# The last stage of a mixture-of-experts step: block 0 of the output normalisation goes to ScalarE and GpSimd

### Which function is being tuned?

```python
def rmsnorm(x, gain):
    y = x * lax.rsqrt(jnp.mean(x * x, axis=-1, keepdims=True) + EPS)
    return y * gain

def trunk_layer(x, cond, ...):
    ...
    y = expert_choice_ffn(h, w_router, w_gate, w_up, w_down)   # scatter-adds 16 experts
    x = x + gate2 * rmsnorm(y, post2_gain)
    return x, states
```

### What does the change do?

Block 0's product, scaling and addition leave VectorE. VectorE first inverts block 0's root, then begins with block 1. ScalarE, after the root of block 1, scales block 0 in place by the inverted root. GpSimd multiplies it by the row and adds it to `x1`. SyncE stores block 0 between block 3 and the first half of block 4.

```diff
--- before.py
+++ after.py
@@ -2442,6 +2442,7 @@
         y_landed = [k.sem(f"y_landed{t}") for t in range(TT)]
         rows_in, x1_in, rooted, added, out_done = (k.sem(n) for n in (
             "g2_rows_in", "x1_in", "y_rooted", "y_added", "out_done"))
+        root_inverted, prompt_scaled, prompt_done = (k.sem(n) for n in ("y_root_inverted", "y0_scaled", "y0_done"))
         OUT_PARTS = [(t, slice(0, D)) for t in range(TT - 1)] + [(TT - 1, slice(0, D // 2)), (TT - 1, slice(D // 2, D))]
         gate_bank, up_bank = (k.bank[0], k.bank[2]), (k.bank[1], k.bank[0])
         h_bank = k.bank[4]
@@ -2469,10 +2470,12 @@
                 sp.wait_ge(s["scattered"], 16 * N_EXP)
                 for t in range(TT):
                     sp.dma_start(y_all[:, t, :], k.d_y[t * P:(t + 1) * P, :]).then_inc(y_landed[t], 16)
-                for n, (t, cs) in enumerate(OUT_PARTS):
+                for n, (t, cs) in enumerate(OUT_PARTS[1:]):
                     sp.wait_ge(added, n + 1)
-                    dst = k.o_yp[:, cs] if t == 0 else k.o_ys[(t - 1) * P:t * P, cs]
-                    sp.dma_start(dst, x1[:, t, cs]).then_inc(out_done, 16)
+                    sp.dma_start(k.o_ys[(t - 1) * P:t * P, cs], x1[:, t, cs]).then_inc(out_done, 16)
+                    if n == 2:
+                        sp.wait_ge(prompt_done, 1)
+                        sp.dma_start(k.o_yp, x1[:, 0, :]).then_inc(out_done, 16)
                 sp.wait_ge(out_done, 16 * len(OUT_PARTS))
 
             @block.gpsimd
@@ -2494,6 +2497,13 @@
                     pool.indirect_dma_start(k.d_y[:, :], bass.IndirectOffsetOnAxis(ap=k.idx[:, e:e + 1], axis=0),
                                             ye[e % 2][:], None, compute_op=ALU.add).then_inc(s["scattered"], 16)
                 pool.wait_ge(s["scattered"], 16 * N_EXP)
+                pool.wait_ge(rows_in, 32)
+                pool.wait_ge(x1_in, 16 * TT)
+                pool.wait_ge(prompt_scaled, 1)
+                pool.tensor_tensor(y_all[:, 0, :], y_all[:, 0, :], row[0], ALU.mult)
+                pool.drain()
+                pool.tensor_tensor(x1[:, 0, :], y_all[:, 0, :], x1[:, 0, :], ALU.add)
+                pool.drain().then_inc(prompt_done, 1)
 
             @block.tensor
             def _(pe):
@@ -2628,6 +2638,10 @@
                     act.drain()
                     act.activation(root[:, t:t + 1], ssq[:, t:t + 1], ACT.Sqrt, bias=k.eps, scale=1.0 / D
                                    ).then_inc(rooted, 1)
+                    if t == 1:
+                        act.wait_ge(root_inverted, 1)
+                        act.activation(y_all[:, 0, :], y_all[:, 0, :], ACT.Copy, scale=rstd[:, 0:1]
+                                       ).then_inc(prompt_scaled, 1)
 
             @block.vector
             def _(dve):
@@ -2695,8 +2709,11 @@
                 def gained(t):
                     return y_gained[:, t, :] if t < y_gained.shape[1] else y_all[:, t, :]
 
-                times_gain(0)
-                for t in range(TT):
+                dve.wait_ge(rooted, 1)
+                dve.reciprocal(rstd[:, 0:1], root[:, 0:1])
+                dve.drain().then_inc(root_inverted, 1)
+                times_gain(1)
+                for t in range(1, TT):
                     if t + 1 < TT:
                         times_gain(t + 1)
                     finish(t, [cs for u, cs in OUT_PARTS if u == t])
```

### What did one profiled run look like?

The page is one execution under the profiler, slowest core; times in us unless marked ns, Lnnn a source line. Parts: engine busy times, 40 slices in busy tenths (PEclk is TensorE's granted clock), DMA queues, the critical chain, the costliest instruction groups (busy, mean ns, idle before and its releaser), DMA issues. The chain is left out here.

```text
span 3452.9 us, 48455 instructions
## 1 busy us (share of the span) xinstructions
PE 3283.9 (95%) x19736; PEld 2716.5 (79%) x19736; DVE 2291.0 (66%) x2433; ACT 1765.4 (51%) x2256; POOL 300.6 (9%) x302
## 2 busy tenths in 40 slices
PE   6899999999999999999979999969999999999995
PEld 3799998989999998999869998846666666666663
DVE  2578547656666665455574352678888888888886
ACT  3444322323333223656573233537777777777774
POOL 0000000001100001311212000010000000100000
PEclk9999999999999999999989999979999999999997
DMA  9422333545555553212436333869999999999998
GB/s 397 183 96 92 126 126 127 186 166 173 175 193 179 182 179 110 72 38 74 128 81 214 119 135 133 310 237 357 397 398 394 376 399 396 382 385 398 397 376 319
DMA packets 176362, 794.49 MB, mean 230 GB/s; under 512 B 17460, under 2 KB 70068, under 8 KB 96948
## 3 DMA queue, kind: packets, MB, share of 16 engines
q1 hardware_dynamic: 158180, 699.81, 54.5%
q0 software_dynamic: 17136, 86.91, 7.6%
q10 hardware_dynamic: 864, 5.27, 0.4%
HBM read 729.48 MB, written 62.46 MB: 229 GB/s over the span
## 5 line engine op out<-in xcount | busy, mean ns | idle before, releaser
L2641 DVE TENSOR_TENSOR expert_lo<-expert_ring,first_expert_hi 128x2048 fp32r<-128x2048 f32 x288 | 659.9, 2292 | 112.1 <-ACT first_expert_hi L2578 108.2
L2578 ACT ACTIVATE first_expert_hi<-expert_ring 128x2048 fp32r<-128x2048 f32 x285 | 546.8, 1919 | 175.4 <-PE bank L2525 175.4
L2524 PE MATMUL bank<-expert_lo,xeT_hi 128*80 128x512 f32 x1024 | 402.1, 393 | 0.0
L510 PE MATMUL bank<-h_hi,part_hi 128*128 128x320 f32 x960 | 301.3, 314 | 8.6 <-DVE part_lo_x L942 4.8
L2523 PE MATMUL bank<-first_expert_hi,xeT_hi 128*80 128x512 f32 x768 | 303.3, 395 | 1.2 <-DVE xeT_lo L2646 1.2
L2525 PE MATMUL bank<-first_expert_hi,xeT_lo 128*80 128x512 f32 x768 | 299.4, 390 | 0.0
L510 PE MATMUL bank<-h_lo,part_hi 128*128 128x320 f32 x960 | 298.0, 310 | 0.0
L942 DVE TENSOR_TENSOR part_lo_x<-part_x,part_hi 128x1024 fp32r<-128x1024 f32 x120 | 149.3, 1244 | 152.9 <-ACT part_hi L759 145.8
L2641 DVE TENSOR_TENSOR expert_lo<-expert_ring,expert_hi 128x2048 fp32r<-128x2048 f32 x96 | 219.6, 2287 | 43.5 <-ACT expert_hi L2578 43.5
L759 ACT ACTIVATE part_hi<-part_x 128x1024 fp32r<-128x1024 f32 x120 | 127.3, 1061 | 216.3 <-PE bank L510 189.2
L510 PE MATMUL bank<-s_hi,part_hi 128*128 128x320 f32 x720 | 226.6, 315 | 4.4 <-DVE part_lo_x L942 4.4
(11 more groups left out here) (413 smaller groups left out, 7640.3 us busy)
## 6 DMA issues: line engine op xcount, KB each, us to landing
expert_ring<-d_wgate SPq DMA_DIRECT2D x128, 1024.0 KB, 7.1
expert_ring<-d_wup_e SPq DMA_DIRECT2D x128, 1024.0 KB, 7.9
expert_ring<-d_wdown SPq DMA_DIRECT2D x128, 1024.0 KB, 10.5
mod_slot<-d_wmod SPq DMA_DIRECT2D x56, 1024.0 KB, 6.3
part_b<-d_win SPq DMA_DIRECT2D x90, 512.0 KB, 3.3
front_ring<-d_wmod SPq DMA_DIRECT2D x40, 1024.0 KB, 7.9
front_ring<-d_win SPq DMA_DIRECT2D x29, 1024.0 KB, 4.9
d_proj<-out_rows POOLq DMA_DIRECT2D x86, 320.0 KB, 2.4
```

The source lines that it names most:

```text
L510: mm = pe.matmul(part_bank[j][:, 0:HALF_T], w, a[:, kk, :], start=(kk == 0 and x == 0), stop=(kk == HALF_K - 1 and x == 2))
L2524: pe.matmul(out[0:CAP, :], a_hi, lo, start=False, stop=False)
L2578: act.activation(w_hi[n % NSPLIT][:], w[:, n % NSLOT].rearrange("p (k n) -> p k n", n=HALF), ACT.Copy).then_inc(s["we_high"], 1)
L2641: dve.tensor_tensor(w_lo[n % NSPLIT][:], w[:, n % NSLOT].rearrange("p (k n) -> p k n", n=HALF), w_hi[n % NSPLIT][:].bitcast(F32), ALU.subt ...
```

### How long did it take before?

| | us |
|---|---|
| median of 3 runs | 3455.91 (3454.31 to 3458.4) |
| the profiled execution, its own time | 3454.72 |
| span of the profiled execution | 3452.9 |
| PE busy | 3283.9 (95%) |
| DVE busy | 2291.0 (66%) |
| ACT busy | 1765.4 (51%) |
| POOL busy | 300.6 (9%) |

### What happened to the run time?

New time over old: 1.0028, so close to no change.

| | before | after |
|---|---|---|
| median of 9 runs each, us | 3455.91 (3453.87 to 3458.4) | 3465.63 (3463.19 to 3467.78) |
| the profiled execution, its own time | 3454.72 | 3466.35 |
| its span | 3452.9 | 3464.6 |
| POOL busy, us | 300.6 | 310.3 |

The ratio is 1.0028, with a 95% interval of 1.0019 to 1.0037: the kernel became slower, by 9.7 us.

What follows compares the result with a forecast made beforehand. VectorE, busy almost without a gap, was to finish block 3 0.5 us later; then the DMA engines bound the end, adding 2.65 us. Together 3.1 us on 3455.9 gave about 3459 us, range 3454.5 to 3462.5.

Steps and rivals of the forecast that it cites:

- VectorE's late start: Last stage: VectorE, spared block 0's 4.70 us, first waits for block 0's root until 3428.38, so gains only about 0.9 us.
- the end on the store queue: After block 3's finish: 3 MB of stores follow instead of 2 MB, adding 2.65 us at 395 GB/s.
- GpSimd's two passes ... hold nothing up: Last stage, block 0: GpSimd's passes, 4.57 us each, run from about 3432.6 to 3442 and delay nothing.
- the wait for block 3's root: Before block 3's gain: ScalarE's 1.89 us scaled copy delays the root to about 3437.1, so VectorE idles 1.4 us.
- a slowing of VectorE beside GpSimd: Last stage, alternative outcome: VectorE slows while GpSimd works, adding 2 to 3 us; no separate chance given.
- GpSimd's 4.57 us for a pass: Last stage, block 0: each of GpSimd's two passes was taken to last 4.57 us.

### Why was the prediction wrong?

The change gives block 0 of the last stage's normalisation to ScalarE and GpSimd, lets VectorE begin with block 1, and stores block 0 behind block 3. The forecast was 3459 us, 3.1 us over before; measured were 3465.63 us, 9.7 us over.

- **What held: VectorE's late start.** It was said that VectorE would save one block of 4.70 us but start later, since it first inverts block 0's root, so that about 0.9 us remain. In the traces its first pass began 11.41 us behind the last scatter's issue before and 15.40 us after: 3.99 us of the 4.70 were gone.
- **What held: the end on the store queue.** It was said that with block 0's store behind block 3's, the end would come 2.65 us later after block 3's finish. It came 2.58 us later, and the kernel before with this store alone moved showed the same 2.58 us.
- **What failed: "GpSimd's two passes ... hold nothing up".** This is the main cause of the outcome. VectorE's finishing passes of blocks 1 and 2 took 6.38 and 6.35 us instead of 2.35 us, because each waited for the end of a GpSimd pass of about 4.4 us, behind which it ended 2.15 to 2.16 us later: 8.0 us together. Only for the store did the step hold, as GpSimd was done with block 0 at 3448.34, before VectorE finished block 3 at 3455.19. With the two passes replaced by fills, which read nothing, every finishing pass of a whole block took 2.35 us again and the kernel 3459.01 us, against 3456.67 us for before on the same chip; in its trace the last stage is 3.35 us longer than before, near the 3.1 us of the forecast. With VectorE's gain products put into PSUM, so that the finishing pass read one operand from SBUF only, that pass was never stretched (742 to 752 ns a piece, though only 0.66 us of it fell beside a GpSimd pass), and the gain pass, still with two, lost the 8.0 us instead. So in these runs the two engines exclude each other where VectorE reads two operands from SBUF and GpSimd reads SBUF too.
- **What became void: the wait for block 3's root.** It was forecast at 1.4 us, since ScalarE's scaled copy delays the later roots. With fills on GpSimd it was there, at 1.35 us. In the changed kernel VectorE came so late that the root was ready.

The sum put right: start +3.99, block moved -4.70, two waits +8.0, a small gap of before that closed -0.2 (its first two gain passes took 4.69 us together, after the change 4.50), makes block 3 7.1 us later (forecast: 0.5); the store adds 2.6; together 9.7 us. The prediction did name a slowing of VectorE beside GpSimd as the other way out, but at 2 to 3 us, with no row behind the figure; measured, it was 8.0 us less the 1.4 us of the void wait, 6.6 us.

The Trainium skill states the rule on the page "SBUF — State Buffer", section "Who interferes with whom": a VectorE instruction with two SBUF inputs contends with a GpSimd instruction that reads SBUF, not with one that only writes it; the ports that the two share are an exclusive lock, and issue order decides who blocks. The runs agree: VectorE's finishing pass took 6.38 and 6.35 us when issued behind a GpSimd pass that reads, 2.35 us beside fills, and 742 to 752 ns a piece with one input in PSUM.

The trace of before held the sign. In an earlier stage a GpSimd multiplication of 128x640 is 1.24 us where it opens first, as in the second cut below, and 2.24 us where it opens 0.10 us behind a VectorE subtraction of 128x1024 with two operands in SBUF, whose end it outlasts by 1.11 us. That subtraction is 1.23 us alone and 1.51 us where it opens beside a GpSimd multiplication, whose end it outlasts by 1.09 us:

```profile
...
746.89 1.23 DVE L942 TENSOR_TENSOR part_lo_b<-part_b,part_hi 128x1024 fp32r<-128x1024 f32 x1
746.99 2.24 POOL L407 TENSOR_TENSOR out_rows<-out_rows,chan 128x640 f32<-128x640 f32 x1 [23.22 <-ACT out_rows L798]
...
```

```profile
...
946.38 1.23 DVE L942 TENSOR_TENSOR part_lo_x<-part_x,part_hi 128x1024 fp32r<-128x1024 f32 x1
...
949.68 1.24 POOL L407 TENSOR_TENSOR out_rows<-out_rows,chan 128x640 f32<-128x640 f32 x1 [3.29 <-ACT out_rows L791]
...
950.50 1.51 DVE L942 TENSOR_TENSOR part_lo_x<-part_x,part_hi 128x1024 fp32r<-128x1024 f32 x1 [2.89 <-ACT part_hi L759]
...
```

The forecast took GpSimd's 4.57 us for a pass from another stretch. That one told nothing of this, since VectorE's work beside it reads one operand from a PSUM bank, and its pieces take 0.68 to 0.69 us there as elsewhere:

```profile
...
1796.63 1.98 DVE L1856 TENSOR_TENSOR y_parts<-bank,z_gate 128x512 f32<-128x512 f32 x3
...
1796.89 9.09 POOL L1813 TENSOR_TENSOR merge_w_lo<-merge_ring,merge_w_hi 128x2048 fp32r<-128x2048 f32 x2 [103.02 <-ACT merge_w_hi L1827]
...
```

The duration itself held, nearly (4.35 to 4.37 us here once GpSimd's own wait is taken off); that such a pass costs the engine beside it nothing did not carry over to company of another kind.

### What carries over to other kernels?

Before a pass goes from VectorE to GpSimd, look at the operands of every VectorE instruction that will run beside it: where it reads two tensors from SBUF and GpSimd reads SBUF as well, each may have to wait out the other's whole pass. Here 4.70 us of work taken off VectorE, of which its late start left 0.7 us, were paid with 8.0 us. Cutting each of GpSimd's passes into four shortened each wait here (no whole-block pass of VectorE took over 3.34 us) but let GpSimd finish block 0 only 2.3 us behind VectorE's last pass; the last stores waited for it, and the stage was as long as with whole passes. A store moved to the end of this stage, whose last stretch is transfers, added its whole transfer time, 2.6 us for 1 MB.

### What did the runs show of the hardware?

- The wait for the other engine lies inside the record of the one that waits: of VectorE's 6.38 us 2.16 lie behind the end of GpSimd's pass, of GpSimd's 5.94 us 4.35 lie behind the end of VectorE's. The "idle before" of these records shows nothing of it; only the mean of one form against its usual 2.35 us does.
- GpSimd's compute work of the stage has one idle time of 2.74 to 2.77 us (labelled issue) in all four kernels that have such work. It stands at the first drain, behind one whole multiplication, one fill or four pieces of a multiplication; the six fills that follow the first one, each with a drain, run 1.9 us apart. What GpSimd does in that time was not tried.
